# A hybrid decoder step: four idle places as a second buffer for value pages, and a new order of the loads

## The chip, the cores and the metric

One core of a Trainium2 chip runs the whole step as one program. The metric is the device time in microseconds of one execution. A core has five engines that run their own instruction streams in order and meet at semaphores: TensorE (matmul, PE in the profile), VectorE (DVE), ScalarE (ACT), GpSimd (POOL) and SyncE (SP), which here does nothing but issue transfers.

## The reference, cut to what matters

One layer of a decoder in which two groups of heads read the same normed input. It is run over a prompt of 2064 tokens and over 8 decoding sequences, each with a cache of 8192 tokens in 64 pages of 128 tokens.

```
proj = rms_norm(h, norm_w) @ w_in                  # 8 blocks of 512 columns
# first group (HGRN2): forget gate, per-token state of 128x128 for each of 4 heads
f_t = lb + (1-lb) * sigmoid(z_t);  S_t = diag(f_t) S_{t-1} + (1-f_t) i_t^T;  o_t = S_t^T q_t
# second group: attention, 4 heads; the decoding sequences read k_past, v_past by pages
k_past = cache_k[l][page_table];  v_past = cache_v[l][page_table]
o = (softmax(q1 k1^T/sqrt(d)) - lam * softmax(q2 k2^T/sqrt(d))) v
out = h + concat(norm(o_rec)*silu(rg), norm(o)*silu(ag)) @ w_out;  y = rms_norm(out)
```

A page of keys is 128 tokens by 512 numbers, 256 KB; a page of values too. All 512 pages of each are read once.

## The kernel before, in words

The prompt is cut into 16 tiles of 128 tokens, and the program goes over them twice. The first phase does the attention of the prompt, the second the recurrent group, the output projection and the last norm. The decoding attention is spread over both: one sequence for every four tiles, as small pieces between the work of the tiles.

The key pages of a sequence go through eight *key slots* in each tile, two pages each. `key_slot` (lines 1544 to 1558) on VectorE multiplies a slot's pages with the query and sums them; the places are the two halves of `Kt`, so slot s is loaded into the place that slot s-2 has left (semaphore `k_used`). The value pages go through four *value quads* in each tile, at s = 0, 2, 4, 6: `value_quad` (line 541) on TensorE multiplies four pages with the weights `pst`. There is one place for four pages, `Vt`, so a quad is loaded when the quad before it has been used (`v_used`).

In the second phase a tile (`b_tile`, line 981 on TensorE) has eight levels, 0 to 7, of a triangular product. At each level VectorE makes the operands (lines 1990 and 1991), TensorE multiplies them (lines 1013 and 1018, waiting for `x_lev`), VectorE copies part of the result into `Am` and takes one key slot: slot l at level l, from 1 to 6 in most tiles and from 2 to 6 in every fourth, the *opening* tiles 0, 4, 8, 12; slot 0 stands ahead of the levels, slot 7 behind the tile's last matmuls (line 1040). Beside the levels TensorE does other work, written out in `beside_level` (line 942): in most tiles the quad s = 0 ahead of level 0, half of the gate's projection and the quad 2 at level 0, the projection of the input i at levels 1 and 2, four quarters of the output projection of the tile before (`out_quarter`, line 928, matmuls at line 938) at levels 3 to 6, the quad 4 at level 4 behind the second quarter, and the quad 6 at level 7. In opening tiles the quarters are at levels 2 to 5 and the quad 4 at level 3. The quarters write the two PSUM banks from which ScalarE copies i (line 1442, semaphore `v_ev`) and VectorE multiplies the gate (`g_ev`), so they wait for these.

In the second phase SyncE issues the loads of keys and values, in an order that is written out by hand (`late_slots`, line 2320): K0 V0 K1 K2 V2 K3 K4 V4 K5 K6 x V6 K7, with K for a key slot, V for a quad's four pages and x for the turned input of the tile after next (`turned_x`, line 2367). Page numbers are read from memory into registers eight at a time (`page_numbers`, line 2292). Every load waits at the head of this queue for its place to be free. The turned inputs of tiles 0 and 1 are loaded in the last tile of the first phase; the projections for tile 0 begin there too (`early_half`, line 425).

The places that the change takes are `U` (two pages), half of `PTs` and `kX`, which hold other things in the first phase, in tile 0 or behind tile 15. ScalarE writes its squares of the output, which nobody reads, over the whole of `PTs` (`squares_b`, line 1379).

Of the kernel before, what the change touches and what calls it, by code (L numbers as in the profile page):

```python
# [8 lines left out]
BF16 = mybir.dt.bfloat16  # L9
# [6 lines left out]
D = 1024  # L16
DC = D // P
G = 512
H = 4
NT = 16  # L20
# [73 lines left out]
def head_before(t, h, n=1):  # L94
    q = t * H + h - n
    return (q // H, q % H) if q >= 0 else None

class Rounds:
# [55 lines left out]
def after(value, free):  # L155

    return value + free

def need(eng, sem, value):  # L160

    if isinstance(value, int) and value <= 0:
        return
    eng.wait_ge(sem, value)

def build(nc, x_prompt, x_sample, cache_k, cache_v, state_hgrn, page_table, meta_tokens, norm_w, w_in, w_out,
# [23 lines left out]
    with ExitStack() as ctx:  # L191
# [3 lines left out]
        def sem(name):  # L195
            return ctx.enter_context(nc.semaphore(name))
# [111 lines left out]
        qPX = PTs[:, 0, H * TR:2 * H * TR].rearrange("p (h t) -> p h t", h=H)  # L308
        fX = PTs[:, 0, 2 * H * TR:3 * H * TR].rearrange("p (h t) -> p h t", h=H)
        kX = Pflat[:, 3 * G:4 * G]  # L310
        kmX = [PTs[:, 1, :], tmpD[:, :]]
        tail_place = [Vt, Kt] + [W[:, n, 4 * u:4 * u + 4, :].rearrange("p (a c) n -> p a c n", a=2) for n in (0, 3, 2) for u in range(2)]
        SX = W[:, 1, :, :].rearrange("p c n -> p (c n)").rearrange("p (s v) -> p s v", v=P)
# [25 lines left out]
        k_st = sem("k_st"); v_st = sem("v_st")  # L339
        dve = sem("dve")  # L340
        k_load = [sem("k_load0"), sem("k_load1")]; v_load = [sem("v_load0"), sem("v_load1")]
        va_load = [sem("va_load0"), sem("va_load1")]
        k_used = sem("k_used"); v_used = sem("v_used"); pst_ready = sem("pst_ready"); t_load = [sem(f"t_load{n}") for n in range(8)]
        d_om = sem("d_om"); d_cmb = sem("d_cmb"); d_mx = sem("d_mx"); d_row = sem("d_row"); d_mxT = sem("d_mxT"); d_mxd = sem("d_mxd")
# [42 lines left out]
        def _(pe):  # L387
# [153 lines left out]
            def value_quad(it, s, g):  # L541

                if g == 0:
                    return
                if s == 0:
                    pe.wait_ge(pst_ready, it + (-3))
                if g < 8:
                    ring = Vt
                    for half in range(2):
                        if g < 4:  # L550
                            pe.wait_ge(va_load[half], (it * 4 + (s // 2 + 1 - 16)) * 32)
                        else:
                            pe.wait_ge(v_load[half], (it * 4 + (s // 2 + 1 - 64)) * 32)
                else:
                    q = 4 * (it - 2 * NT) + s // 2
                    ring = tail_place[q % 8]
                    pe.wait_ge(t_load[q % 8], 64 * (q // 8 + 1))
                for j in range(4):
                    mm = pe.matmul(PD[32 * j:32 * j + HC, :], pst[:, (2 * s + j) * HC:(2 * s + j + 1) * HC], ring[:, j // 2, j % 2, :],  # L559
                                   start=False, stop=False, skip_group_check=True)  # L560
                mm.then_inc(v_used, 1)

# [365 lines left out]
            def out_quarter(t, quarter, rows=P):  # L928

                if quarter == 0:  # L930
                    pe.wait_ge(yT_ev, after(2 * t + 2, ONE_ON))
                    pe.wait_ge(wO, 32)
                    pe.wait_ge(v_ev, t + 2)
                elif quarter == 2:
                    pe.wait_ge(g_ev, t + 2)
                b = quarter // 2
                for c in range(4 * (quarter % 2), 4 * (quarter % 2) + 4):
                    mm = pe.matmul(PS[0:rows, b, :], yTs[:, c, 0:rows], Wo[:, c, b * G:(b + 1) * G], start=(c == 0), stop=(c == DC - 1))  # L938
                if quarter == 3:
                    mm.then_inc(h_mm, 1)  # L940

            def beside_level(t, g, l, opening, first):

                it = t + NT
                if first:
                    if l == 0:
                        pe.wait_ge(v_ev, 1)
                        turned_half(1, 0, 0)
                        value_quad(it, 2, g)
                    elif l == 2:  # L950
                        turned_half(1, 0, 1)
                    elif l == 3:
                        value_quad(it, 4, g)
                    elif l == 4:
                        d_sum(g)
                elif opening:
                    if l == 0:
                        project_half(t, 2, 0)
                        value_quad(it, 2, g)
                    elif l == 1:  # L960
                        project_half(t, 2, 1)
                    elif l in (2, 3, 4, 5):
                        out_quarter(t - 1, l - 2)
                    if l == 3:
                        value_quad(it, 4, g)
                    elif l == 4:
                        d_sum(g)
                else:
                    if l == 0:
                        project_half(t, 3, 1)  # L970
                        value_quad(it, 2, g)
                    elif l in (1, 2):
                        project_half(t, 2, l - 1)
                    elif l in (3, 4, 5, 6):
                        out_quarter(t - 1, l - 3)
                    if l == 4:
                        value_quad(it, 4, g)
                if l == 7:
                    value_quad(it, 6, g)

            def b_tile(t, g, first=False):
# [5 lines left out]
                if first:  # L987
                    first_front(g)
                elif opening:
                    opening_front(n, g)  # L990
                else:
                    if n > 1:
                        turned_half(n, 1, 0)
                        turned_half(n, 1, 1)
                        turned_half(n, 0, 0)
                        turned_half(n, 0, 1)
                    value_quad(t + NT, 0, g)
                    project_half(n, 3, 0)
                if not first:
                    pe.wait_ge(ya_load, 16 * t)  # L1000
                    y_transposes(t - 1)
# [129 lines left out]
        def _(act):  # L1131
# [244 lines left out]
            tail_out(2)  # L1376
            tail_out(3)
            tail_out(4)
            squares_b = PTs[:, :, :].rearrange("p a n -> p (a n)")
            xT_flat = flat(xT[:, :, :])  # L1380

            def d_exponent(k):
# [908 lines left out]
        def _(sp):  # L2291
            def page_numbers(index, count):
                _, numbers = nc.values_load_multi_w_load_instructions(  # L2293
                    pages[:, bass.ds(index, count)], engines=[mybir.EngineType.SP], min_val=0, max_val=kc.shape[0] - 1)
                return numbers

            def page_pair(cache, dst, pair, s, free, uses):
                need(sp, free, uses)
                for u, page in enumerate(pair):
                    sp.dma_start(dst[:, u, :], cache[bass.ds(page, 1), :, :].rearrange("a t n -> t (a n)")).then_inc(s, 16)  # L2300
# [12 lines left out]
            def key_pair(it, s, pair):  # L2313
                page_pair(kc, Kt[:, s % 2], pair, k_load[s % 2], k_used, after(8 * it + (s - 1), TWO_FREE))

            def value_pairs(it, s, four):
                for half in range(2):
                    page_pair(vc, Vt[:, half], four[2 * half:2 * half + 2], v_load[half], v_used, after(4 * (it - 4) + s // 2, ONE_ON))

            def late_slots(t, keys, values):  # L2320

                it = t + NT
                key_pair(it, 0, keys[0:2])
                value_pairs(it, 0, values[0:4])
                key_pair(it, 1, keys[2:4])
                more_keys = page_numbers(16 * it + 8, 8)
                key_pair(it, 2, keys[4:6])
                value_pairs(it, 2, values[4:8])
                key_pair(it, 3, keys[6:8])
                more_values = page_numbers(16 * (it - 4) + 8, 8)  # L2330
                key_pair(it, 4, more_keys[0:2])
                value_pairs(it, 4, more_values[0:4])
                key_pair(it, 5, more_keys[2:4])
                keys = page_numbers(16 * (it + 1), 8) if t + 1 < NT else None
                key_pair(it, 6, more_keys[4:6])
                if t + 2 <= NT:
                    turned_x(t + 2)
                values = page_numbers(16 * (it - 3), 8) if t + 1 < NT else None
                value_pairs(it, 6, more_values[4:8])
                key_pair(it, 7, more_keys[6:8])  # L2340
                return keys, values

            load_tail(sp, xbuf, ax_in)
            load_x(sp, x0, ax0_in, 0)
# [17 lines left out]
            with sp.Fori(4, NT - 2) as it:  # L2362
                slots(it, ORDER_K, lambda: next_x(it))

            slots(NT - 2, ORDER_K)

            def turned_x(t):

                if t == 0:
# [8 lines left out]
                elif t == NT:  # L2378
                    sp.dma_start(xbuf[:, 0:DC * TR], xT_dram[NT, :, 0:DC * TR]).then_inc(x_in[0], 16)

            slots(NT - 1, ORDER_K, lambda: turned_x(0))
            turned_x(1)

            keys, values = page_numbers(16 * NT, 8), page_numbers(16 * (NT - 4), 8)
            for t in range(NT):
                keys, values = late_slots(t, keys, values)

            sp.wait_ge(v_used, after(4 * 28, ONE_ON))
# [91 lines left out]
```

## Time and profile before

| what | us |
|---|---|
| median of 3 timed runs | 2189.02 (2188.37 to 2190.45) |
| profiled execution, its own time | 2182.45 |
| span of its instructions | 2180.8 |
| TensorE busy | 1952.5 (90%) |
| VectorE busy | 1610.8 (74%) |
| mean granted TensorE clock | 0.951 |

### The profile page before, as it was taken

Reading aid. Unit: us, or ns where it says so; the run is one execution under the profiler, and the core shown is the slowest. Engines: PE = TensorE matmul, PEld = TensorE weight load, DVE = VectorE, ACT = ScalarE, POOL = GpSimd, SP = SyncE. Lnnn points to the kernel's source line nnn. Section 1 sums busy time; section 2 is a strip of 40 time slices with the busy share of each in tenths; the row PEclk is TensorE's granted clock in tenths of the full one; section 3 lists DMA queues with packets and bytes.
Section 4 is the critical chain, followed back from the end, with each engine's and each line's share of the span. In section 5 each row is a group of like instructions: output and inputs, shape, how many; then the busy total and the mean of one; then the engine's idle time right before and its main releaser. Section 6 shows DMA issues by size and latency. Waiting matters only on the chain.

```text
span 2180.8 us, 33601 instructions
## 1 busy us (share of the span) xinstructions
PE 1952.5 (90%) x10618; PEld 1227.8 (56%) x10618; DVE 1610.8 (74%) x3464; ACT 514.6 (24%) x1274; POOL 230.9 (11%) x443
## 2 busy tenths in 40 slices
PE   7899999987988898897778999999989998899887
PEld 4445445543544445456555776676657776677543
DVE  3588777776777777876677877778778876788853
ACT  2223333332443343343300111111101111011110
POOL 1000121111111111120130000000000000000021
PEclk9899999999999899999988999999999999999978
DMA  6354466534534334454355554555545554555664
GB/s 227 106 166 154 154 215 204 188 116 145 168 126 145 111 121 145 150 203 155 119 196 163 171 181 138 179 184 171 170 159 169 170 178 131 179 183 170 187 219 123
DMA packets 165766, 356.66 MB, mean 164 GB/s; under 512 B 21040, under 2 KB 25920, under 8 KB 165600
## 3 DMA queue, kind: packets, MB, share of 16 engines
q1 hardware_dynamic: 131536, 240.41, 34.1%
q0 software_dynamic: 34064, 114.19, 15.9%
q8 instruction: 86, 1.41, 0.3%
q14 instruction: 80, 0.66, 0.1%
HBM read 322.52 MB, written 32.00 MB: 163 GB/s over the span
## 4 chain that ended last, share of the span: by engine, by line
PE 58%; DVE 19%; SPq 8%; issue 7%; DMA 5%; ACT 2%; POOLq 0%; POOL 0%; DVEq 0%; ACTq 0%
PE PT L421 15%; PE PS L826 9%; SPq L2293 6%; PE PS L807 5%; DMA Vt<-in_cache_v_dram 5%; PE PD L559 5%; PE PS L503 5%; PE PO L527 4%; DVE sc L1553 3%; DVE Kt L1548 3%; SPq L2300 2%; PE PT L512 2%; DVE negm L1569 2%; PE PS L938 1%; PE PS L704 1%
## 5 line engine op out<-in xcount | busy, mean ns | idle before, releaser
L421 PE MATMUL PT<-W,xT 128*128 128x512 f32 x960 | 439.2, 606 | 1.3 <-ACT xT L1154 1.3
L1548 DVE TENSOR_TENSOR Kt<-Kt,qb 128x1024 f32<-128x1024 f32 x256 | 312.3, 1220 | 13.2 <-DMA Kt<-in_cache_k_dram 13.1
L1553 DVE TENSOR_REDUCE sc<-Kt 128x16 f32<-128x1024 f32 x256 | 312.1, 1219 | 8.0
L421 PEld LDWEIGHTS PT<-W,xT 128*128 128x128 f32 x960 | 180.2, 196 | 196.6 <-issue 194.4
L938 PE MATMUL PS<-region 128*128 128x512 f32 x512 | 233.5, 599 | 5.4 <-ACT Pr L1442 5.0
L1191 ACT ACTIVATE Pr<-PS,negm 128x512 f32<-128x512 f32 (+7 forms) x192 | 165.4, 865 | 167.0 <-DVE negm L1567 149.1
L559 PE MATMUL PD<-Vt,pst 128*8 128x512 f32 x912 | 128.3, 635 | 70.6 <-DMA Vt<-in_cache_v_dram 70.6
L527 PE MATMUL PO<-region,PTs 128*128 128x128 f32 x1088 | 149.4, 289 | 25.2 <-issue 24.6
L527 PEld LDWEIGHTS PO<-region,PTs 128*128 128x128 f32 x1088 | 138.1, 201 | 43.6 <-issue 32.1
L1569 DVE TENSOR_REDUCE negm<-PS 128x1 f32<-128x640 f32 (+3 forms) x64 | 65.4, 1021 | 128.1 <-PE PS L503 128.1
L503 PE MATMUL PS<-region,Q 64*128 64x512 f32 (+3 forms) x640 | 146.4, 569 | 8.1 <-ACT Pr L1191 8.1
L938 PEld LDWEIGHTS PS<-region 128*128 128x128 f32 x512 | 92.9, 192 | 100.9 <-issue 100.3
L807 PE MATMUL PS<-W,normw 128*128 128x256 f32 x496 | 148.4, 381 | 0.0
L2157 POOL DMA_DIRECT2D Vt<-in_cache_v_dram x192 | 103.5, 539 | 371.2 <-PE PD L559 297.0
L1208 ACT ACTIVATE PTs<-PT 128x512 f32<-128x512 f32 (+3 forms) x160 | 85.2, 533 | 215.4 <-PE PT L512 215.3
L512 PEld LDWEIGHTS PT<-ident,Pr 128*128 128x128 f32 x544 | 62.6, 144 | 110.3 <-issue 96.4
L1567 DVE TENSOR_REDUCE negm<-PS 128x1 f32<-128x1024 f32 (+7 forms) x128 | 103.6, 851 | 26.2 <-PE PS L503 25.4
L826 PE MATMUL PS<-normw,W 128*128 128x128 f32 x960 | 112.2, 275 | 0.0
L826 PEld LDWEIGHTS PS<-normw,W 128*128 128x128 f32 x960 | 109.6, 192 | 0.9 <-issue 0.8
L512 PE MATMUL PT<-ident,Pr 128*128 128x128 f32 x544 | 94.7, 291 | 15.9 <-DVE Pr L1600 12.8
L807 PEld LDWEIGHTS PS<-W,normw 128*128 128x128 f32 x496 | 95.0, 192 | 13.3
L1446 ACT ACTIVATE Pr<-PT 128x512 f32<-128x512 f32 x16 | 9.6, 598 | 348.8 <-PE PT L1027 348.8
(405 smaller groups left out, 2699.4 us busy)
## 6 DMA issues: line engine op xcount, KB each, us to landing
Kt<-in_cache_k_dram SPq DMA_DIRECT2D x512, 256.0 KB, 3.2
Vt<-in_cache_v_dram SPq DMA_DIRECT2D x264, 256.0 KB, 3.6
Vt<-in_cache_v_dram POOLq DMA_DIRECT2D x192, 256.0 KB, 4.3
W<-in_w_in_dram SPq DMA_DIRECT2D x4, 2048.0 KB, 18.9
xT_scratch<-xT POOLq DMA_DIRECT2D x16, 512.0 KB, 6.1
W<-in_w_in_dram POOLq DMA_DIRECT2D x4, 2048.0 KB, 10.4
region<-in_x_prompt_dram POOLq DMA_DIRECT2D x16, 448.0 KB, 4.2
out_dram<-region POOLq DMA_DIRECT2D x16, 448.0 KB, 3.4
```

Source lines behind the costliest of these rows:

```text
L421: mm = pe.matmul(Pj, xT[:, c, :], W[:, b, c, :], start=(c == 0), stop=(c == DC - 1))
L503: mm = pe.matmul(PS[:, 2 * s + a, 0:n], Q[rows, h, :], KT[rows, h, first + o:first + o + n], start=not ends, stop=True, skip_group_check=ends)
L512: mm = pe.transpose(Pw[:, u:u + P], Pr[:, PLACE[t, h, c][0], o + u:o + u + P], ident[:, :])
L527: mm = pe.matmul(PO[:, h * P:(h + 1) * P], PTs[:, n % 2, u * P:(u + 1) * P], V[:, k + u, h * P:(h + 1) * P], start=(k + u == 0), stop=(k + ...
L559: mm = pe.matmul(PD[32 * j:32 * j + HC, :], pst[:, (2 * s + j) * HC:(2 * s + j + 1) * HC], ring[:, j // 2, j % 2, :], start=False, stop=Fa ...
L807: mm = pe.matmul(PS[:, ROWS_BANK[b], a], rowsx, W[:, b, c, a], start=(c == 0 and a.start == 0), stop=(c == DC - 1), skip_group_check=True)
L826: mm = pe.matmul(PS[:, TURNED_BANK[b], h * P:(h + 1) * P], W[:, b, c, h * P:(h + 1) * P], x[:, c, :], start=(c == 0), stop=(c == DC - 1))
L938: mm = pe.matmul(PS[0:rows, b, :], yTs[:, c, 0:rows], Wo[:, c, b * G:(b + 1) * G], start=(c == 0), stop=(c == DC - 1))
L1191: act.activation(Pr[:, PLACE[t, h, c][s], 0:w], pair(s, w), ACT.Exp, bias=negm[:, h % 2, c, s:s + 1], accum_out=total).then_inc(p_done, 1)
L1548: link(ve.tensor_tensor(kp, kp, qb[:, :].unsqueeze(1).to_broadcast([P, 2, G]), ALU.mult))
L1553: ve.tensor_reduce(sc[:, g % 2, bass.ds(r16, 2), :].rearrange("p a c -> p (a c)"), kp.rearrange("p a (c d) -> p (a c) d", d=64), X, ALU.ad ...
L2293: _, numbers = nc.values_load_multi_w_load_instructions(pages[:, bass.ds(index, count)], engines=[mybir.EngineType.SP], min_val=0, max_val ...
```

## The change

Quads 2 and 6 of every tile of the second phase but tile 0 go to four places of their own, `second`, with semaphores of their own, `w_load`. So a quad's load waits for the quad before the last one; in tile 0, and for the first quad of tile 1, for the last one as before. The order on SyncE is written anew: in a tile from 1 on it is V4 K2 K3 V6 K4 V0' K5 K6 K7 V2' K0' x K1', with the strokes for the next tile. The turned inputs of tiles 0 and 1 are issued ahead of K5 in the last but one and the last tile of the first phase. The output projection does its two banks in the other order and waits for the gate first, for i second. In tile 1 the second half of the gate's projection follows its first half directly. The squares go to half of `PTs`, as 16-bit numbers.

```diff
+def in_second(t, s):
+    return t > 0 and s % 4 == 2
+def of_ring(t, s):
+    if in_second(t, s):
+        return 2 * (t - 1) + s // 4
+    return s // 2 if t == 0 else 4 + 2 * (t - 1) + s // 4
...
+        second = [U[:, 0:G], U[:, G:D], PTs[:, 0, :], kX]
...
+                        elif in_second(it - NT, s):
+                            ring = second
+                            pe.wait_ge(w_load[half], (of_ring(it - NT, s) + 1) * 32)
                         else:
-                            pe.wait_ge(v_load[half], (it * 4 + (s // 2 + 1 - 64)) * 32)
+                            pe.wait_ge(v_load[half], (of_ring(it - NT, s) + 1) * 32)
...
                 if quarter == 0:
-                    pe.wait_ge(v_ev, t + 2)
+                    pe.wait_ge(g_ev, t + 2)
                 elif quarter == 2:
-                    pe.wait_ge(g_ev, t + 2)
-                b = quarter // 2
+                    pe.wait_ge(v_ev, t + 2)
+                b = 1 - quarter // 2
...
                     if l == 0:
-                        project_half(t, 3, 1)
+                        if t > 1:
+                            project_half(t, 3, 1)
...
                     project_half(n, 3, 0)
+                    if n == 1:
+                        project_half(n, 3, 1)
...
-            squares_b = PTs[:, :, :].rearrange("p a n -> p (a n)")
+            squares_b = PTs[:, 1, :].bitcast(BF16)
...
             def value_pairs(it, s, four):
+                before = 1 if (it, s) in ((NT, 0), (NT, 2), (NT, 4), (NT, 6), (NT + 1, 0)) else 2
+                used = after(4 * (it - 4) + s // 2 + 1 - before, ONE_ON)
+                for u, page in enumerate(four):
+                    need(sp, v_used, used)
...
+            def late_slots(t, keys, more_values):
+                it = t + NT
                 value_pairs(it, 4, more_values[0:4])
+                more_keys = page_numbers(16 * it + 8, 8)
+                key_pair(it, 2, keys[4:6])
+                values = page_numbers(16 * (it - 3), 8) if t + 1 < NT else None
+                key_pair(it, 3, keys[6:8])
+                value_pairs(it, 6, more_values[4:8])
+                key_pair(it, 4, more_keys[0:2])
+                if t + 1 < NT:
+                    value_pairs(it + 1, 0, values[0:4])
                 key_pair(it, 5, more_keys[2:4])
                 keys = page_numbers(16 * (it + 1), 8) if t + 1 < NT else None
                 key_pair(it, 6, more_keys[4:6])
+                more_values = page_numbers(16 * (it - 3) + 8, 8) if t + 1 < NT else None
+                key_pair(it, 7, more_keys[6:8])
+                if t + 1 < NT:
+                    value_pairs(it + 1, 2, values[4:8])
+                    key_pair(it + 1, 0, keys[0:2])
                     turned_x(t + 2)
+                    key_pair(it + 1, 1, keys[2:4])
+                return keys, more_values
...
-            slots(NT - 1, ORDER_K, lambda: turned_x(0))
-            turned_x(1)
+            slots(NT - 2, ORDER_K, lambda: turned_x(0), 5)
+            slots(NT - 1, ORDER_K, lambda: turned_x(1), 5)
```

`first_slots` does the same for tile 0, with the loads of quads 0 and 2 of tile 1 at its end; the load of quad 2 waits there for tile 0 to be done with `U` (`s_upd`).

## Rows read from the trace of the kernel before

**Rows 1.** The page's part 4: the chain that ended last, shares of the span by line.
```profile
PE PT L421 15%; PE PS L826 9%; SPq L2293 6%; PE PS L807 5%; DMA Vt<-in_cache_v_dram 5%; PE PD L559 5%; PE PS L503 5%; PE PO L527 4%; DVE sc L1553 3%; DVE Kt L1548 3%; SPq L2300 2%; PE PT L512 2%; DVE negm L1569 2%; PE PS L938 1%; PE PS L704 1%
```

**Rows 2.** TensorE's waits, 1108 to 2080 us: us in total, times, longest.
```profile
PE PD L559 <- DMA Vt<-in_cache_v_dram: 60.1, 24, 5.9
...
PE PS L938 <- ACT Pr L1442: 5.0, 15, 0.3
```

**Rows 3.** Timeline of TensorE, tile 2 (start us, us, engine, line, operation).
```profile
1246.97 1.04 PE L559 MATMUL PD<-Vt,pst 128*8 128x512 f32 x8
...
1251.93 0.61 PE L1018 MATMUL PS<-region 128*128 128x128 f32 x4
...
1259.80 1.04 PE L559 MATMUL PD<-Vt,pst 128*8 128x512 f32 x8 [3.38 <-DMA Vt<-in_cache_v_dram]
...
1263.05 1.06 PE L1040 MATMUL PS<-Pr 128*128 128x128 f32 x8
```

**Rows 4.** Timeline of TensorE, line 1040 alone: the ends of other tiles.
```profile
1204.54 1.06 PE L1040 MATMUL PS<-Pr 128*128 128x128 f32 x8
...
1321.36 1.06 PE L1040 MATMUL PS<-Pr 128*128 128x128 f32 x8
...
1883.69 1.06 PE L1040 MATMUL PS<-Pr 128*128 128x128 f32 x8
...
1998.29 1.06 PE L1040 MATMUL PS<-Pr 128*128 128x128 f32 x8
...
2053.36 1.06 PE L1040 MATMUL PS<-Pr 128*128 128x128 f32 x8
```

**Rows 5.** Timeline of VectorE, tile 2.
```profile
1246.72 1.22 DVE L1548 TENSOR_TENSOR Kt<-Kt,qb 128x1024 f32<-128x1024 f32 x1
...
1249.44 0.42 DVE L1991 TENSOR_TENSOR region<-region 128x256 f32<-128x256 f32 x1
```

**Rows 6.** Timelines of VectorE and SyncE, tile 0.
```profile
1108.61 1.22 DVE L1553 TENSOR_REDUCE sc<-Kt 128x16 f32<-128x1024 f32 x1
...
1111.29 2.48 SPq L2300 DMA_DIRECT2D Vt<-in_cache_v_dram  x4
...
1113.96 9.90 SPq L2300 DMA_DIRECT2D Kt<-in_cache_k_dram  x4
```

**Rows 7.** Timeline of SyncE, tile 2; issues merged (us: first start to last end).
```profile
1237.09 1.88 SPq L2300 DMA_DIRECT2D Vt<-in_cache_v_dram  x4
...
1240.62 6.33 SPq L2300 DMA_DIRECT2D Kt<-in_cache_k_dram  x4
...
1253.04 1.89 SPq L2300 DMA_DIRECT2D Vt<-in_cache_v_dram  x4
...
1255.11 1.90 SPq L2300 DMA_DIRECT2D Kt<-in_cache_k_dram  x4
...
1261.37 1.89 SPq L2300 DMA_DIRECT2D Vt<-in_cache_v_dram  x4
```

**Rows 8.** DMA issues of 1255 to 1256, then 1240.5 to 1241.6: median us to landing.
```profile
Kt<-in_cache_k_dram SPq DMA_DIRECT2D x2, 256.0 KB, 4.8
...
Kt<-in_cache_k_dram SPq DMA_DIRECT2D x2, 256.0 KB, 3.1
```

**Rows 9.** A stretch's busy us (PE, PEld, DVE, ACT, POOL), granted clock, DMA share, GB/s.
```profile
994.30:999.50 5.20, 5.14 (x27) 5.17 (x28) 4.82 (x15) 1.06 (x1) 0.00 (x0) 0.56 0.01 3
```

**Rows 10.** Timelines of TensorE and VectorE, end of the first phase.
```profile
994.36 5.84 PE L442 MATMUL PT<-xbuf,W 128*128 128x128 f32 x31 [9.29 <-DMA xbuf<-xT_scratch]
...
991.72 1.23 DVE L1548 TENSOR_TENSOR Kt<-Kt,qb 128x1024 f32<-128x1024 f32 x1 [4.57 <-DMA Kt<-in_cache_k_dram]
...
1012.31 1.23 DVE L1569 TENSOR_REDUCE negm<-PS 128x1 f32<-128x1024 f32 x1 [5.45 <-PE PS L503]
```

**Rows 11.** Timelines of TensorE and VectorE, tile 4.
```profile
1370.37 1.04 PE L559 MATMUL PD<-Vt,pst 128*8 128x512 f32 x8 [0.23 <-DMA Vt<-in_cache_v_dram]
...
1373.72 1.22 DVE L1548 TENSOR_TENSOR Kt<-Kt,qb 128x1024 f32<-128x1024 f32 x1
```

More of the change, by code:

```diff
@@ L341, in build @@
         k_load = [sem("k_load0"), sem("k_load1")]; v_load = [sem("v_load0"), sem("v_load1")]
+        w_load = [sem("w_load0"), sem("w_load1")]
         va_load = [sem("va_load0"), sem("va_load1")]
@@ L547, in value_quad @@
                 if g < 8:
-                    ring = Vt
+                    ring = [Vt[:, j // 2, j % 2, :] for j in range(4)]
                     for half in range(2):
@@ L551, in value_quad @@
                             pe.wait_ge(va_load[half], (it * 4 + (s // 2 + 1 - 16)) * 32)
+                        elif in_second(it - NT, s):
+                            ring = second
+                            pe.wait_ge(w_load[half], (of_ring(it - NT, s) + 1) * 32)
                         else:
-                            pe.wait_ge(v_load[half], (it * 4 + (s // 2 + 1 - 64)) * 32)
+                            pe.wait_ge(v_load[half], (of_ring(it - NT, s) + 1) * 32)
                 else:
                     q = 4 * (it - 2 * NT) + s // 2
-                    ring = tail_place[q % 8]
+                    ring = [tail_place[q % 8][:, j // 2, j % 2, :] for j in range(4)]
                     pe.wait_ge(t_load[q % 8], 64 * (q // 8 + 1))
                 for j in range(4):
-                    mm = pe.matmul(PD[32 * j:32 * j + HC, :], pst[:, (2 * s + j) * HC:(2 * s + j + 1) * HC], ring[:, j // 2, j % 2, :],
+                    mm = pe.matmul(PD[32 * j:32 * j + HC, :], pst[:, (2 * s + j) * HC:(2 * s + j + 1) * HC], ring[j],
                                    start=False, stop=False, skip_group_check=True)
@@ L932, in out_quarter @@
                     pe.wait_ge(wO, 32)
+                    pe.wait_ge(g_ev, t + 2)
+                elif quarter == 2:
                     pe.wait_ge(v_ev, t + 2)
-                elif quarter == 2:
-                    pe.wait_ge(g_ev, t + 2)
-                b = quarter // 2
+                b = 1 - quarter // 2
                 for c in range(4 * (quarter % 2), 4 * (quarter % 2) + 4):
@@ L2316, in value_pairs, with first_slots @@
             def value_pairs(it, s, four):
[L2317 to L2322, printed above, removed]
+                before = 1 if (it, s) in ((NT, 0), (NT, 2), (NT, 4), (NT, 6), (NT + 1, 0)) else 2
+                used = after(4 * (it - 4) + s // 2 + 1 - before, ONE_ON)
+                for u, page in enumerate(four):
+                    need(sp, v_used, used)
+                    if in_second(it - NT, s):
+                        dst, done = second[u], w_load[u // 2]
+                    else:
+                        dst, done = Vt[:, u // 2, u % 2, :], v_load[u // 2]
+                    sp.dma_start(dst, vc[bass.ds(page, 1), :, :].rearrange("a t n -> t (a n)")).then_inc(done, 16)
+            def first_slots(keys, values):
+                it = NT
                 key_pair(it, 0, keys[0:2])
@@ L2327, in late_slots @@
                 key_pair(it, 2, keys[4:6])
+                more_values = page_numbers(16 * (it - 4) + 8, 8)
                 value_pairs(it, 2, values[4:8])
                 key_pair(it, 3, keys[6:8])
-                more_values = page_numbers(16 * (it - 4) + 8, 8)
+                value_pairs(it, 4, more_values[0:4])
                 key_pair(it, 4, more_keys[0:2])
-                value_pairs(it, 4, more_values[0:4])
+                keys = page_numbers(16 * (it + 1), 8)
+                key_pair(it, 5, more_keys[2:4])
+                values = page_numbers(16 * (it - 3), 8)
+                key_pair(it, 6, more_keys[4:6])
+                value_pairs(it, 6, more_values[4:8])
+                key_pair(it, 7, more_keys[6:8])
+                turned_x(2)
+                value_pairs(it + 1, 0, values[0:4])
+                key_pair(it + 1, 0, keys[0:2])
+                more_values = page_numbers(16 * (it - 3) + 8, 8)
+                sp.wait_ge(s_upd, after(1, ONE_ON))
+                value_pairs(it + 1, 2, values[4:8])
[3 more added lines that the diff above has]
+                it = t + NT
+                value_pairs(it, 4, more_values[0:4])
+                more_keys = page_numbers(16 * it + 8, 8)
+                key_pair(it, 2, keys[4:6])
+                values = page_numbers(16 * (it - 3), 8) if t + 1 < NT else None
+                key_pair(it, 3, keys[6:8])
+                value_pairs(it, 6, more_values[4:8])
+                key_pair(it, 4, more_keys[0:2])
+                if t + 1 < NT:
+                    value_pairs(it + 1, 0, values[0:4])
                 key_pair(it, 5, more_keys[2:4])
@@ L2335, in late_slots @@
                 key_pair(it, 6, more_keys[4:6])
-                if t + 2 <= NT:
+                more_values = page_numbers(16 * (it - 3) + 8, 8) if t + 1 < NT else None
+                key_pair(it, 7, more_keys[6:8])
+                if t + 1 < NT:
+                    value_pairs(it + 1, 2, values[4:8])
+                    key_pair(it + 1, 0, keys[0:2])
                     turned_x(t + 2)
[L2338 to L2341, printed above, removed]
+                    key_pair(it + 1, 1, keys[2:4])
+                return keys, more_values
             load_tail(sp, xbuf, ax_in)
@@ L2363, in _ @@
                 slots(it, ORDER_K, lambda: next_x(it))
-            slots(NT - 2, ORDER_K)
             def turned_x(t):
@@ L2379, in turned_x @@
                     sp.dma_start(xbuf[:, 0:DC * TR], xT_dram[NT, :, 0:DC * TR]).then_inc(x_in[0], 16)
-            slots(NT - 1, ORDER_K, lambda: turned_x(0))
-            turned_x(1)
+            slots(NT - 2, ORDER_K, lambda: turned_x(0), 5)
+            slots(NT - 1, ORDER_K, lambda: turned_x(1), 5)
             keys, values = page_numbers(16 * NT, 8), page_numbers(16 * (NT - 4), 8)
-            for t in range(NT):
+            keys, values = first_slots(keys, values)
+            for t in range(1, NT):
                 keys, values = late_slots(t, keys, values)
```

## The prediction, made before the changed kernel ran

> **What bounds the kernel now.** I read the chain of waits first. The largest single pieces on it are matmuls, but the value pages stand there twice: as a transfer that the chain waits for (`Vt<-in_cache_v_dram`, 5%) and as SyncE's reading of page numbers ahead of it (`SPq L2293`, 6%) [rows 1]. Then the table of who waited for whom, for TensorE in the second phase alone: 60.1 us in 24 waits for value pages, and 5.0 us in 15 waits of 0.3 us for ScalarE's copy at line 1442 [rows 2]. That is all that the second phase could give back by better loading.
>
> Then the timeline of tile 2, a tile as ten of the sixteen are (2, 3, 5, 6, 7, 9, 10, 11, 13, 14). TensorE has its third value quad at 1246.97, begins level 6 at 1251.93 and stands 3.38 us before the fourth quad at 1259.80 [rows 3]. The last matmuls of a tile (line 1040) measure tiles: 1204.54 to 1321.36 is two tiles of 58.41, 1883.69 to 1998.29 two of 57.30, so 57.86 for a tile of this kind, and tile 15, which waits for no page, takes 2053.36 - 1998.29 = 55.07 [rows 4]. VectorE has little room within the levels: it takes key slot 5 at 1246.72, and the operation that lets TensorE into level 6 ends at 1249.86, 2.1 us before TensorE comes there [rows 3, 5].
>
> **The change part by part.**
>
> *The second buffer.* Each value quad may be loaded one quad earlier, so the wait before the fourth quad goes: 57.86 - 55.07 = 2.8 us in each of the ten tiles, 28 in all; the other 32 us of the 60.1 lie in tiles 0, 1, 4, 8 and 12.
>
> *The new order on SyncE.* This queue issues key pages and value pages in one written order, and a wait at its head holds all behind it. Tile 0 shows that: VectorE was through with key slot 1 at 1109.83, which frees the place of slot 3, but SyncE was waiting for the first quad to issue value pages (1111.29, 2.48 long), and slot 3 went out only at 1113.96, right behind them [rows 6]. In the new order the next tile's first four value pages stand between key slots 4 and 5. They go into `Vt`, which this tile's third quad has to leave first. So the load of key slot 5 now waits for the third quad. Today it is issued at 1240.62, and its quad's pages need nothing of this sort [rows 7].
>
> What that costs in tile 2, step by step. The third quad ends at 1246.97 + 1.04 = 1248.01 [rows 3], 0.33 earlier without the copy's wait: 1247.68. SyncE follows a quad after 0.53 (1260.84 to 1261.37) and needs 1.89 for four pages [rows 3, 7]: 1250.10. Key slot 5 follows 0.18 behind, its second page 0.52 later: 1250.80. A pair of key pages right behind four value pages takes 4.8 us to land, against 3.1 alone [rows 8]; I take 4.8, since the pair is in just that place: 1255.6. VectorE wanted it at 1246.72 [rows 5], so it stands 8.9 us. The operation that lets level 6 begin ends 3.14 after the slot's start (1246.72 to 1249.86): 1258.7. TensorE would be there at 1251.93 - 0.33 = 1251.6 and now stands 7.1 us where it stood 0.
>
> The clock. After a long wait TensorE comes back at the lower of its two levels: behind the 9.29 us wait before 994.36 the granted clock of the next 5.2 us was 0.56 [rows 9, 10], while the 3.38 us before tile 2's fourth quad left the quad at its usual 1.04 [rows 3]. I take it that a wait of 7.1 is long enough: 5.2 x (1 - 0.56) = 2.3 us. Together 9.4 us for each block, and a tile of 55.07 - 0.33 + 9.4 = 64.1 against 57.86: **6.3 us longer, 63 in ten tiles.** From below: pages that land after 3.1 and no loss of clock give 5.4, a tile of 60.1, +2.3, or +23. From above: VectorE has no lead left after the block, and key slot 6, behind another reading of page numbers (slot 5's and slot 6's four issues take 6.33 us with one between them [rows 7]), may be late too; with 2.5 us for that, 66.7, +8.9, or +89. The cover that hid key slot 5 was the early issue; nothing else covers it.
>
> One rule speaks against this reckoning. The Trainium skill (DMA: Bandwidth & Descriptors, section Issuing engines are not separate DMA queues) holds that the sequencer's time to issue is usually small beside the transfer. By that the order on SyncE would not matter, the 63 would drop out, and the sum would be that of the first rival below. Here no issue is slow; it is the wait in front of it that is long, and the trace disagrees with a reading that leaves the order out, by the 4.1 us from 1109.83 to 1113.96.
>
> *The other tiles of the phase.* Tile 1 has the block as well (7.1), the opening tiles 4, 8 and 12 in a milder form: in tile 4 the third quad is at 1370.37, key slot 5 at 1373.72 [rows 11]; the same steps put the slot's pages at 1371.41 + 7.92 = 1379.3, 5.6 late. That is 7.1 + 3 x 5.6 = 24 against the 32 us of waits that go. Of tile 0's waits not all comes back, as VectorE paces its later levels; I take 5. Sum -32 + 24 + 5 = -3, between -12 and +12, with the half of the gate's projection that moves ahead in tile 1 in it.
>
> *The loads of the turned inputs.* The first is issued a tile earlier. Today TensorE stands 9.29 us for it at 994.36, alone of all in phase one [rows 10]. That wait goes, but VectorE at that place waits 4.57 for key pages until 991.72, which nothing moves, and later idles 5.45 until TensorE brings scores at 1012.31 [rows 10]. What VectorE can use is that idle time: -5.5, between 0 and -9.3. SyncE's place for it in tile 14 comes after its store is done, so nothing is held up.
>
> *The banks of the output projection exchanged.* The 0.33 is in the sum above: the gate is multiplied by VectorE before level 3's operands in ten tiles, and in opening tiles before TensorE's level 2. The squares written in half the width keep their place beside idle ScalarE: nothing.
>
> **Sum.** 63 - 3 - 5.5 = +54.5 us on the profiled execution's 2182.45 (span 2180.8 and 1.65 around it), so 2237. The median of the timed runs, 2189.02, is 6.6 higher, and the same difference on it gives 2243.5; I say 2243.
>
> **The rivals.**
>
> *A: the overlap goes through, faster.* The waits for value pages vanish and key slot 5 is in time. This is what the Trainium skill's page Trainium Kernel Development and Optimization (Best Practices) promises of double buffering; no run here has shown it for this loop. For it: 60.1 + 5.0 us stand in [rows 2], and the turned input brings 5.5. Price: -55 to -70, some 2189 - 60 = 2129. It decides itself at one place: the third quad would have to end before about 1246.72 - 7.92 = 1238.8, where it is at 1248.01, so nine microseconds earlier beside VectorE. Against it: TensorE cannot enter a level before VectorE has made its operands.
>
> *B: the two cancel.* If the block costs what the lower bound says and the five other tiles and the input bring their most: 23 - 12 - 9.3 = +2, 2191, no change within 0.2%.
>
> *C: more than one key slot is late.* Slots 2 to 4 now stand behind value pages and page numbers too. For each further 3 us in ten tiles 30 us more: 2275 and above. Against it: TensorE's 2.1 us of room at level 6 covers a small delay, and they wait for no late quad.
>
> **How the numbers follow.** The forecast has 0.72, A 0.14, B 0.06, C 0.08. The lower end at 2190 takes in most of B, the upper end at 2278 the bound of +89; left out are A and part of C. About 0.2% (4.4 us) is what a measurement of this kernel can tell from no change. Faster 0.14, same 0.06, slower 0.80.
>
> **What would show it.** Right: waits of TensorE for value pages nearly gone; VectorE waiting at line 1548 for key pages, some 8 us in each tile from 1 to 14 but little in tile 15; TensorE waiting at the sixth level for VectorE; its clock at the lower level behind that; tiles of 64 us; no wait for `xbuf` at the end of phase one. Wrong: key slot 5 on time with the next tile's value pages issued ahead of it, or tiles of 55.

## The result, and the profile after

The changed kernel takes **2234.76 us** (median of 4 runs, 2233.66 to 2235.60); the kernel before took 2188.69 beside it. The ratio is 1.0216, with a 95% interval from 1.0193 to 1.0239: slower by some 46 us, where 54 were forecast (2243, range 2190 to 2278). The two profiled executions stand further apart, 2234.0 against 2180.8 of span, and it is their 53.2 us that the tables below account for.

The chain of waits, by line, answers to [rows 1]. The reading of page numbers on SyncE (6%) and the value transfers (5%) (1% is left of the transfers) have given way to key pages and to the output projection (line 955, with the exchanged banks):

```profile
PE PT L435 13%; PE PS L824 9%; PE PS L843 8%; PE PS L955 8%; PE PD L576 5%; PE PS L517 4%; PE PO L541 4%; DMA Kt<-in_cache_k_dram 3%; DVE Kt L1568 3%; DVE sc L1573 3%; PE PS L1038 2%; PE PT L526 2%; DVE negm L1589 2%; PE PS L721 1%; DMA Vt<-in_cache_v_dram 1%
```

TensorE's waits from 1095 to 2130 us (us in total, times, longest), against [rows 2]. The value pages are down from 60.1 to 3.5 us and ScalarE's copy is gone. In their place TensorE waits for the operands that VectorE makes for a level:

```profile
PE PS L1038 <- DVE region L2011: 85.4, 19, 7.7
PE PS L1038 <- DVE Pr L2011: 25.1, 11, 4.2
...
PE PD L576 <- DMA Vt<-in_cache_v_dram: 3.5, 2, 2.0
```

VectorE in the same stretch, its first row:

```profile
DVE Kt L1568 <- DMA Kt<-in_cache_k_dram: 101.1, 34, 8.9
```

Tile 2 shows how the one becomes the other. SyncE's timeline (start, us, engine, line, operation; issues merged), against [rows 7]: the four value issues of the next tile sit after key slot 4, and key slot 5 is the first pair of the row behind them. The queue stands idle from 1239.69 to 1249.99:

```profile
1238.84 0.85 SPq L2320 DMA_DIRECT2D Kt<-in_cache_k_dram  x2
1249.99 1.88 SPq L2345 DMA_DIRECT2D Vt<-in_cache_v_dram  x4
1252.05 12.71 SPq L2320 DMA_DIRECT2D Kt<-in_cache_k_dram  x6
```

VectorE, against [rows 5]: key slot 5 begins 7.84 us after VectorE was ready for it.

```profile
1257.07 1.22 DVE L1568 TENSOR_TENSOR Kt<-Kt,qb 128x1024 f32<-128x1024 f32 x1 [7.84 <-DMA Kt<-in_cache_k_dram]
...
1259.80 0.42 DVE L2011 TENSOR_TENSOR region<-region 128x256 f32<-128x256 f32 x1
```

TensorE, against [rows 3]. The third quad releases SyncE at 1249.79; one quarter of the output projection later there is nothing left to do, and level 6 starts after 6.49 us. The same eight matmuls of line 955 take 3.60 us before the wait and 4.59 behind it:

```profile
1248.75 1.04 PE L576 MATMUL PD<-Vt,pst 128*8 128x512 f32 x8
...
1250.27 3.60 PE L955 MATMUL PS<-region 128*128 128x512 f32 x8
1260.36 1.19 PE L1038 MATMUL PS<-region 128*128 128x128 f32 x4 [6.49 <-DVE region L2011]
1261.34 4.59 PE L955 MATMUL PS<-region 128*128 128x512 f32 x8
...
1269.66 1.06 PE L1060 MATMUL PS<-Pr 128*128 128x128 f32 x8
```

Two tile ends, against [rows 4] (tile 1's, and tile 14's and 15's): tile 2 takes 1269.66 - 1206.88 = 62.78, tile 15, which has no next tile to load for, 54.76.

```profile
1206.88 1.06 PE L1060 MATMUL PS<-Pr 128*128 128x128 f32 x8
...
2053.24 1.06 PE L1060 MATMUL PS<-Pr 128*128 128x128 f32 x8
2108.00 1.06 PE L1060 MATMUL PS<-Pr 128*128 128x128 f32 x8
```

All sixteen of these rows, differenced, place the time (lines 1040 and 1060). The first part ends, and tile 0 begins, where TensorE starts line 844 at 1087.93 before and line 861 at 1089.84 after; what follows tile 15 is 1.4 shorter:

| part | before | after | change | predicted |
|---|---|---|---|---|
| until the second phase | 1087.93 | 1089.84 | +1.9 | -5.5 |
| the ten common tiles | 579.4 (57.9 each) | 637.6 (63.8 each) | +58.3 | +63 |
| tiles 0, 1, 4, 8, 12 | 331.0 | 325.8 | -5.2 | -3 |
| tile 15 | 55.07 | 54.76 | -0.3 | not named |

### The profile page after: what moved, and what is told of

It is laid out like the page before. It is cut to its first block, busy times and chain, and to the rows that moved or that the text cites. A ratio compares the mean times of both kernels' runs of the same rounds, so it can differ in the third digit from the quotient of the medians.

```text
span 2234.0 us, 33602 instructions
## 1 busy us (share of the span) xinstructions
PE 1974.2 (88%) x10618; PEld 1235.5 (55%) x10618; DVE 1614.9 (72%) x3464; ACT 514.4 (23%) x1274; POOL 229.6 (10%) x443
## 4 chain that ended last, share of the span: by engine, by line
PE 69%; DVE 17%; issue 5%; DMA 5%; SPq 2%; ACT 2%; POOLq 0%; POOL 0%; DVEq 0%; ACTq 0%
PE PT L435 13%; PE PS L824 9%; PE PS L843 8%; PE PS L955 8%; PE PD L576 5%; PE PS L517 4%; PE PO L541 4%; DMA Kt<-in_cache_k_dram 3%; DVE Kt L1568 3%; DVE sc L1573 3%; PE PS L1038 2%; PE PT L526 2%; DVE negm L1589 2%; PE PS L721 1%; DMA Vt<-in_cache_v_dram 1%
## 5 line engine op out<-in xcount | busy, mean ns | idle before, releaser
L955 PE MATMUL PS<-region 128*128 128x512 f32 x512 | 250.7, 636 | 0.4 <-ACT region L1419 0.4
L955 PEld LDWEIGHTS PS<-region 128*128 128x128 f32 x512 | 101.2, 209 | 104.6 <-issue 104.0
L1038 PE MATMUL PS<-region 128*128 128x128 f32 x192 | 36.8, 322 | 85.5 <-DVE region L2011 85.4
L576 PE MATMUL PD<-Vt,pst 128*8 128x512 f32 x672 | 93.9, 631 | 13.0 <-DMA Vt<-in_cache_v_dram 13.0
```

## The experiments

Eight kernels ran. The first three take the block apart.

**One line moved.** The next tile's first value pages go from ahead of key slot 5 to behind key slot 6:

```diff
-                if t + 1 < NT:
-                    value_pairs(it + 1, 0, values[0:4])
                 key_pair(it, 5, more_keys[2:4])
                 keys = page_numbers(16 * (it + 1), 8) if t + 1 < NT else None
                 key_pair(it, 6, more_keys[4:6])
+                if t + 1 < NT:
+                    value_pairs(it + 1, 0, values[0:4])
```

> The changed kernel, with the next tile's first four value pages issued behind key slot 6 instead of ahead of key slot 5. Theory (key slot 5 is held up in SyncE's queue by the wait for the third quad): the waits of VectorE for key pages and those of TensorE at level 6 go, tiles of the common kind take about 55 us instead of 63, the time falls to about 2130 us (2120 to 2150). Rival 1 (the second places or their transfers slow the key pages by sharing the transfer engines, wherever they stand in the order): the waits stay, 2220 us or more. Rival 2 (the exchanged banks or the moved projection cost it): unchanged at 2235.

Measured: 2142.34 us (2141.01 to 2144.48), ratio to before 0.9798 [0.9765, 0.9830]. Moving it turns a loss of 2.2% into a gain of 2.0%. Tile 2 ends 54.77 after tile 1, and of VectorE's 101.1 us of waits for key pages 15.1 are left, most of them in opening tiles:

```profile
1200.74 1.06 PE L1060 MATMUL PS<-Pr 128*128 128x128 f32 x8
...
1255.51 1.06 PE L1060 MATMUL PS<-Pr 128*128 128x128 f32 x8
```
```profile
DVE Kt L1568 <- DMA Kt<-in_cache_k_dram: 15.1, 15, 1.8
```

**Half the way.** The same lines go between the reading of `keys` and key slot 6.

```diff
                 keys = page_numbers(16 * (it + 1), 8) if t + 1 < NT else None
+                if t + 1 < NT:
+                    value_pairs(it + 1, 0, values[0:4])
                 key_pair(it, 6, more_keys[4:6])
```

> The changed kernel, with the next tile's first four value pages issued between key slots 5 and 6, behind the reading of page numbers. Theory: the same wait now holds up key slot 6, which is wanted 4.4 us later than slot 5, so VectorE stands some 4.5 us there and TensorE some 3 us at level 7 instead of 6.5 at level 6; between the changed kernel and the one with the pages behind slot 6: about 2170 us (2150 to 2195). Rival 1 (contention, not the wait): about as slow as the changed kernel, since the same bytes go at the same time.

Measured: 2187.88 us, ratio 0.9987 [0.9960, 1.0015], 18 us above the expected 2170 but within its bounds. The wait moves with the place: in tile 2 it is key slot 6 that is late, by 3.33 us, and TensorE waits at level 7.

```profile
1245.89 1.22 DVE L1568 TENSOR_TENSOR Kt<-Kt,qb 128x1024 f32<-128x1024 f32 x1 [3.33 <-DMA Kt<-in_cache_k_dram]
```
```profile
1249.18 1.09 PE L1038 MATMUL PS<-Pr 128*128 128x128 f32 x4 [2.53 <-DVE Pr L2011]
```

**The wait without the transfers.** SyncE waits for the third quad ahead of key slot 5, as in the change, but the four issues come behind key slot 6.

```diff
+                if t + 1 < NT:
+                    need(sp, v_used, after(4 * (it - 4) + 3, ONE_ON))
                 key_pair(it, 5, more_keys[2:4])
                 keys = page_numbers(16 * (it + 1), 8) if t + 1 < NT else None
                 key_pair(it, 6, more_keys[4:6])
+                if t + 1 < NT:
+                    value_pairs(it + 1, 0, values[0:4])
```

> The changed kernel with SyncE's wait for the third quad left ahead of key slot 5, but the four value pages themselves issued behind key slot 6. Theory: the wait is the larger part of the block, the four issues (1.9 us) and the slower landing behind them (1.7 us) the smaller: VectorE stands some 4.5 us at slot 5 instead of 7.9, TensorE some 3 us at level 6 instead of 6.5, about 2175 us (2160 to 2200). Rival 1 (contention with the value pages' transfers): the waits go with the transfers out of the way, 2130 us.

Measured: 2195.58 us (2193.30 to 2199.86), ratio 1.0032 [1.0014, 1.0050], 21 us above the expected 2175 and near its upper bound. Of the 92.4 us between the first experiment and the change, the wait alone makes 53.2, and the four transfers in front of the key pages the other 39.2. Tile 2, VectorE and then TensorE: key slot 5 late by 4.01, slot 6 by another 1.05 (in the change, tile 2's slot 6 came without a wait), and TensorE's waits at levels 6 and 7:

```profile
1247.76 1.23 DVE L1568 TENSOR_TENSOR Kt<-Kt,qb 128x1024 f32<-128x1024 f32 x1 [4.01 <-DMA Kt<-in_cache_k_dram]
...
1253.28 1.23 DVE L1568 TENSOR_TENSOR Kt<-Kt,qb 128x1024 f32<-128x1024 f32 x1 [1.05 <-DMA Kt<-in_cache_k_dram]
```
```profile
1243.26 1.04 PE L576 MATMUL PD<-Vt,pst 128*8 128x512 f32 x8
...
1251.05 0.68 PE L1038 MATMUL PS<-region 128*128 128x128 f32 x4 [2.66 <-DVE region L2011]
...
1256.57 0.68 PE L1038 MATMUL PS<-Pr 128*128 128x128 f32 x4 [1.41 <-DVE Pr L2011]
```

From the third quad's end to key slot 5 are 1257.07 - 1249.79 = 7.28 us in the change and 1247.76 - 1244.30 = 3.46 here. Of the 3.82 between them 2.06 is the queue (1249.99 to 1252.05) and 1.5 the landing: the median of slot 5's two pages, in the change and then here, by the DMA issues of 1252 to 1253 and 1243 to 1247:

```profile
Kt<-in_cache_k_dram SPq DMA_DIRECT2D x2, 256.0 KB, 4.2
```
```profile
Kt<-in_cache_k_dram SPq DMA_DIRECT2D x2, 256.0 KB, 2.7
```

**The smaller parts of the change alone**, on the kernel before. First, the two loads of turned inputs issued earlier:

```diff
-            slots(NT - 2, ORDER_K)
+            slots(NT - 2, ORDER_K, lambda: turned_x(0), 5)
...
-            slots(NT - 1, ORDER_K, lambda: turned_x(0))
-            turned_x(1)
+            slots(NT - 1, ORDER_K, lambda: turned_x(1), 5)
```

> The kernel before with only the two turned inputs issued earlier. The prediction's own term: -5.5 us (2183). Theory after the changed kernel's trace: TensorE no longer waits for the input but stands behind VectorE, which waits for key pages at the same place and then makes the norm: -2 to +1 us, no change that can be measured.

Measured: 2191.52 us, ratio 1.0013 [0.9986, 1.0040]: nothing. TensorE's 9.29 us for `xbuf` [rows 10] are gone, but two shorter waits stand in their place: 4.22 us for VectorE, and 1.98 for nothing that the profile names ("issue"):

```profile
996.99 0.88 PE L512 MATMUL PT<-ident,Pr 128*128 128x128 f32 x4 [4.22 <-DVE Pr L1600]
...
1002.73 2.54 PE L527 MATMUL PO<-region,PTs 128*128 128x128 f32 x16 [1.98 <-issue]
...
1017.34 5.46 PE L442 MATMUL PT<-xbuf,W 128*128 128x128 f32 x32 [2.49 <-ACT U L1242]
```

The stretch from 1012 to 1040 (busy us of each engine, granted clock, DMA share, GB/s) of the kernel before, then of this one:

```profile
1012.00:1040.00 28.00, 23.01 (x170) 18.49 (x169) 20.66 (x36) 11.82 (x25) 2.16 (x4) 1.00 0.23 76
```
```profile
1012.00:1040.00 28.00, 23.02 (x161) 18.55 (x160) 19.07 (x32) 11.82 (x25) 2.16 (x4) 0.94 0.27 95
```

VectorE's two waits there fall from 4.57 + 5.45 to 3.92 + 4.06, a gain of 2.0; then the 32 matmuls that begin at 1017.34 take 5.46 us where they took 3.84 in the kernel before, 1.6 lost at a lower granted clock. In the change they take 5.43. That the early load brings the lower clock is not shown (see the early input, below).

Second, the banks of the output projection:

```diff
-                    pe.wait_ge(v_ev, t + 2)
+                    pe.wait_ge(g_ev, t + 2)
                 elif quarter == 2:
-                    pe.wait_ge(g_ev, t + 2)
-                b = quarter // 2
+                    pe.wait_ge(v_ev, t + 2)
+                b = 1 - quarter // 2
```

> The kernel before with only the two banks of the output projection exchanged. Theory: the 15 waits of 0.33 us for ScalarE's copy go, 5 us on TensorE, but in most tiles the fourth quad waits for its pages just behind, so what is saved is stood out there: 0 to -2 us, no change that can be measured. Rival (the waits lie on the path by themselves): -5 us.

Measured: 2192.36 us, ratio 1.0025 [1.0006, 1.0044]: no gain. The 5.0 us for ScalarE go, and the waits for value pages rise from 60.1 to 64.1, so TensorE only came earlier to a quad that was late anyway:

```profile
PE PD L559 <- DMA Vt<-in_cache_v_dram: 64.1, 22, 6.4
```

**Is it the buffer at all?** In the kernel before the third quad ends at 1248.01 [rows 3], and the next value pages are issued at 1253.04 [rows 7]: their place had been free for 5 us. SyncE was issuing x and reading page numbers. So, with the one buffer, only this:

```diff
                 key_pair(it, 6, more_keys[4:6])
+                value_pairs(it, 6, more_values[4:8])
                 if t + 2 <= NT:
                     turned_x(t + 2)
                 values = page_numbers(16 * (it - 3), 8) if t + 1 < NT else None
-                value_pairs(it, 6, more_values[4:8])
                 key_pair(it, 7, more_keys[6:8])
```

> The kernel before, with one place for the value pages as it has, and only the fourth quad's load moved in SyncE's order from behind the turned input and the reading of page numbers to right behind key slot 6. Theory (what made the fourth quad wait was its place in the queue, not the one buffer): the 2.8 us waits in the ten common tiles and most of those of tiles 0, 1, 4, 8 and 12 for the fourth quad go, 30 to 48 us less than before, with no second buffer at all. Rival (the one buffer makes it wait): less than 10 us.

Measured: 2129.82 us (2126.53 to 2133.93), ratio 0.9729 [0.9697, 0.9762]: 59 us less than the kernel before beside it (2188.41), more than the 30 to 48 expected. The two profiled executions lie 48.5 apart. SyncE in tile 2 issues the fourth quad's pages at 1242.10, 0.2 us after the third quad (1240.86, 1.04 long), and the ten common tiles take 55.06 each. TensorE's third quad, SyncE, then what is left of TensorE's waits for value pages:

```profile
1240.86 1.04 PE L559 MATMUL PD<-Vt,pst 128*8 128x512 f32 x8
```
```profile
1234.51 6.29 SPq L2300 DMA_DIRECT2D Kt<-in_cache_k_dram  x4
1242.10 1.88 SPq L2300 DMA_DIRECT2D Vt<-in_cache_v_dram  x4
1244.03 0.43 SPq L2377 DMA_DIRECT2D xbuf<-xT_scratch  x1
```
```profile
PE PD L559 <- DMA Vt<-in_cache_v_dram: 16.0, 8, 6.0
```

**Two versions that go further.** On the first experiment, the third quad's pages go behind key slot 2:

```diff
-                value_pairs(it, 4, more_values[0:4])
                 more_keys = page_numbers(16 * it + 8, 8)
                 key_pair(it, 2, keys[4:6])
+                value_pairs(it, 4, more_values[0:4])
```

> The changed kernel with the next tile's first value pages behind key slot 6, and besides the third quad's load moved from ahead of key slot 2 to behind it. Theory: in the three opening tiles key slot 2 no longer stands behind the wait for the first quad, VectorE's waits for key pages there (some 3.5 us in each) go: 3 to 10 us less than with slot 6 alone, about 2135. Rival (opening tiles are bound by VectorE's own chain and the TensorE waits at level 7 stay): no change.

Measured: 2125.39 us (2123.47 to 2128.54), ratio 0.9711 [0.9680, 0.9742], 17 us below the first experiment, where 3 to 10 were expected. The three opening tiles fall from 207.5 to 197.8 us together, 9.7 of the 14.5 us between the two profiled executions, and VectorE hardly waits for keys:

```profile
DVE Kt L1568 <- DMA Kt<-in_cache_k_dram: 1.4, 2, 1.1
```

And the one-buffer kernel with the banks exchanged as well:

> The kernel before with two edits: the last value quad's load right behind key slot 6 (as in e6_v6_ahead), and the output projection's banks in the other order (as in e5_banks_alone). One buffer for value pages as before. Theory: the exchange of the banks gained nothing alone because the 5.0 us it takes away stood out again in the wait before the fourth quad; with that wait gone the 5.0 us come through, so 5 us less than e6_v6_ahead: ratio to before about 0.971, some 2125 us (2121 to 2129). Then one buffer in a good order equals the second buffer in a good order (e7_v4_after_k2, 0.9711), and the four places are worth nothing. Rival: VectorE sets the tile now, and TensorE's 0.33 us per tile is taken back by a wait for VectorE: 2130 as e6, ratio 0.973.

Measured: 2128.89 us (2123.54 to 2133.88) beside 2191.16 for the kernel before, ratio 0.9741 [0.9697, 0.9785]. By the times the two versions with one buffer can't be told apart, nor can this one from the second-buffer kernel above. The trace does tell a part: the common tile goes from 1308.55 - 1253.49 = 55.06 to 1308.37 - 1253.59 = 54.78 here, which is the 0.3 us of ScalarE's wait, 2.8 us in ten tiles. In the kernel above it is 1309.34 - 1254.56 = 54.78, with two buffers. The ends of tiles 2 and 3, one buffer and exchanged banks, then two buffers:

```profile
1253.59 1.06 PE L1040 MATMUL PS<-Pr 128*128 128x128 f32 x8
1308.37 1.06 PE L1040 MATMUL PS<-Pr 128*128 128x128 f32 x8
```
```profile
1254.56 1.06 PE L1060 MATMUL PS<-Pr 128*128 128x128 f32 x8
1309.34 1.06 PE L1060 MATMUL PS<-Pr 128*128 128x128 f32 x8
```

## Why the prediction was right, and where it was not

**The block: right, as a mechanism and in size.** The next tile's value pages wait for the third quad at the head of SyncE's queue, key slot 5 waits behind them, VectorE waits for its pages and TensorE for VectorE at level 6. Moving that one pair of lines removes nearly all of it (the ten common tiles then take 55.1 in the mean); leaving only the wait brings back 53 of the 92 us. Predicted for tile 2 were 8.9 us of wait on VectorE and 7.1 on TensorE; measured 7.84 and 6.49, the latter 6.7 in the mean of the ten common tiles. The tile without the block was put at 55.07 - 0.33 = 54.74 and is 54.76 in tile 15. The block was put at 9.4 and is 63.8 - 54.8 = 9.0.

**The clock: right, in kind and in size.** Of the 9.0 us, 6.7 are the wait; 2.3 remain, as predicted. From level 6 to the tile's end TensorE is busy nearly throughout and takes 7.95 us in the first experiment (1255.51 - 1247.56), at a granted clock of 1.00. In the changed kernel the same stretch takes 10.04 in the mean of the ten common tiles, at granted clocks of 0.73 to 0.85, so about 2 of the 2.3 are the clock's (0.05 is another wait). Tile 2 is one of the mildest, with 1269.66 - 1260.36 = 9.30, a loss of 1.35; tile 14 loses 2.64. The length of the wait does not order them: behind 6.58 us in tile 10 the eight matmuls that took 4.59 above took 5.88. The first row is level 6 in the first experiment, the second those matmuls in tile 10 of the changed kernel:

```profile
1247.56 0.61 PE L1038 MATMUL PS<-region 128*128 128x128 f32 x4
```
```profile
1781.00 5.88 PE L955 MATMUL PS<-region 128*128 128x512 f32 x8
```

Three stretches of tile 2 behind the wait (the third number from the end is the granted clock):

```profile
1260.30:1262.00 1.70, 1.64 (x5) 1.35 (x6) 1.63 (x5) 0.00 (x0) 0.00 (x0) 0.50 0.26 100
1262.00:1265.70 3.70, 3.70 (x8) 1.62 (x7) 3.60 (x7) 0.00 (x0) 0.00 (x0) 0.82 0.17 39
1265.70:1270.00 4.30, 4.30 (x37) 3.17 (x35) 3.03 (x7) 0.73 (x2) 0.00 (x0) 1.00 0.53 183
```

**The landing: 4.2 us, not 4.8.** The two pages behind four value pages were taken from a pair in such a place [rows 8]. The pair that stands directly behind a long idle queue and four pages lands in 4.2, against 2.7 without them. The block was put 0.4 us too high, and this step alone by 0.6.

**The early input: wrong, the term of the sum that failed.** "What VectorE can use is that idle time: -5.5." Alone it brought nothing measurable. TensorE's 9.29 us for the input went, but VectorE's waits there fell by 2.0 in that run, not by 5.5, since its wait for key pages stayed and TensorE's projection was only part of what it waited for afterwards. The change's first part came out at +1.9, 7.4 above the forecast. Of the +1.9, 1.7 stands already ahead of the place where TensorE had waited for the input, at the causal matmuls (line 498, 512 in the change). Before, then after:

```profile
980.83 0.28 PE L498 MATMUL PS<-causal,identb 128*128 128x128 bf16 x2 [1.16 <-ACT Pr L1191]
...
1087.93 2.04 PE L844 MATMUL PT<-tmpD,ones 24*128 24x512 f32 x2 [1.92 <-DVE tmpD L1635]
```
```profile
982.50 0.29 PE L512 MATMUL PS<-causal,identb 128*128 128x128 bf16 x2 [1.15 <-ACT Pr L1211]
...
1089.84 2.04 PE L861 MATMUL PT<-tmpD,ones 24*128 24x512 f32 x2 [1.92 <-DVE tmpD L1655]
```

Between the two rows lie 107.1 us before and 107.3 after. In all ten traces the six kernels with the early load take 104.6 to 107.5 us for it, 106.8 in the mean, and the four without 105.0 to 108.3, 106.9 in the mean. So the term is nothing where -5.5 was put. Nor is the lower clock behind it shown to be its doing: the 32 matmuls that took 5.46 us in the fourth experiment take 3.84 in the second, which has the early load, and 5.19 in the eighth, which has not.

**The other tiles and the banks.** The five tiles came to -5.2 where -3 was put, within its bounds, but not by its steps: in tile 4 key slot 5 was to be 5.6 late, and instead four slots wait in a row, 1.62, 0.72, 0.74 and 0.47 us, since slots 2 to 5 all stand behind the third quad's pages, with page numbers read in between (in the seventh experiment, where those pages go behind slot 2, the three opening tiles are 9.7 us shorter). The banks' 0.33 was rightly in the tile's sum, though alone it could not show.

**What came out by chance.** +58.3 for +63, +1.9 for -5.5 and -5.2 for -3, with tile 15's -0.3 and 1.4 less in the tail, make 53.2 before rounding, against 54.5. Errors cancel: the first part was put 7.4 too low; the common tiles were put 4.7 too high, the five other tiles 2.2 and the rest 1.7. The medians differ by 46, since those of the kernel before lie some 6 to 10 us above its profiled execution and those of the change do not; the forecast carried a difference of 6.6 over to the change, and that is most of the 8 us by which it was high.

**The rivals.** A, the overlap that goes through, needed the third quad nine microseconds earlier, and it did not come earlier. But its time, 2129, is what the same buffers give in another order (2125), so the price was about right, and two places on the queue decided. The Trainium skill's advice to double-buffer (Trainium Kernel Development and Optimization, Best Practices) finds no support in the common tiles, which take 54.78 with one buffer and with two. What the second buffer is worth in the opening tiles no pair of runs separates: the three take 197.8 in the seventh experiment and 200.2 in the eighth, with one buffer, in other orders. B, that the two cancel, did not come true here; the half-way order is where they do (2187.88). C holds mostly in the opening tiles and cheaply: of VectorE's 101.1 us, 82.7 are eleven waits for slot 5 in tile 1 and the common tiles, and the 23 others are of 1.6 us or less. On the order of the queue, the Trainium skill's rule that issue time is small beside the transfer (DMA: Bandwidth & Descriptors, Issuing engines are not separate DMA queues) fits the issues only loosely: 0.85 us for two pages that land in 2.7 to 4.2, and the 2.06 us of four pages ahead of slot 5 are over half of the 3.82 that their transfers cost tile 2. It says nothing of a wait ahead of an issue, and that wait alone cost 53 us.

**A reason of the prediction that fell.** It said that "each value quad may be loaded one quad earlier, so the wait before the fourth quad goes", as the buffer's merit. The sixth experiment shows that this wait was not for a place but for a turn in the queue. What stays open is the 16 to 22 us of value waits left in tiles 0, 1, 4, 8 and 12 of the one-buffer versions, and whether the best of both orders is below 2125.

## What to carry to other kernels

A queue that issues loads in a written order is a chain of waits: before a load is moved ahead, ask when its place comes free, and which loads behind it are needed sooner than that. Before adding a buffer, compare the moment when the place is freed with the moment of the issue; if they lie apart, the order is the fault, and moving one line may be worth as much as more memory: here it brought 59 us with one buffer. A wait of one engine that goes may come back as shorter waits elsewhere.

## What the runs showed of the hardware

Page loads landed later right behind others: in tile 2 two key pages of 256 KB landed in 2.7 us behind an idle queue and in 4.2 directly behind four value pages. And the clock lost some 2 us behind a wait: behind one of 6.49 us it was granted 0.50 for 1.7 us and 0.82 for another 3.7, which is 1.35 us of that tile; behind the waits of 6.3 to 7.7 us in the ten common tiles the loss was 1.35 to 2.64 us, some 2 in the mean.
